# RMS squares summed on VectorE, and conv statistics on one summed tile in the second half's mixer

## The diff under test

It has four parts. In `norm2` ScalarE writes `u_hi` directly from `x` times the gain (before, over a tile in `sc` and a copy), VectorE makes `u_lo` from `x` by one operation per tile, the squares are placed between these, and VectorE adds the eight tiles of squares to two, which TensorE then sums. In the mixer, the taps are spread anew over the head steps. The four conv tiles are added to one before the mean, and the four tiles of squares to one before the variance, on VectorE. The variance's matmul moves from between two up blocks to within the first, before its seventh output tile. One of ScalarE's squares and three weight splits of VectorE move in order.

```diff
@@ -67,10 +67,10 @@
 NBLK = START + 4 * (FFN_A + FFN_B) + EVEN_A + EVEN_B + ODD_A + ODD_M + ODD_B + DEPTH * LAYER2
 
 
-TAP_PLAN = {1: ((0, 0, 3), (0, 3, 3)), 2: ((0, 6, 3), (0, 9, 3)), 3: ((0, 12, 3), (0, 15, 3)),
-            4: ((0, 18, 3), (0, 21, 3)), 5: ((0, 24, 3), (0, 27, 4)), 6: ((1, 0, 3), (1, 3, 3)),
-            7: ((1, 6, 3), (1, 9, 3)), 8: ((1, 12, 3), (1, 15, 3)), 9: ((1, 18, 3), (1, 21, 4)),
-            10: ((1, 25, 3), (1, 28, 3))}
+TAP_PLAN = {1: ((0, 0, 3), (0, 3, 3)), 2: ((0, 6, 3), (0, 9, 4)), 3: ((0, 13, 3), (0, 16, 4)),
+            4: ((0, 20, 3), (0, 23, 4)), 5: ((0, 27, 4), (1, 0, 3)), 6: ((1, 3, 3), (1, 6, 4)),
+            7: ((1, 10, 3), (1, 13, 4)), 8: ((1, 17, 3), (1, 20, 4)), 9: ((1, 24, 2), (1, 26, 2)),
+            10: ((1, 28, 2), (1, 30, 1))}
 
 
 PARAMS = [("c", 8), ("mod_b", NVEC * 8), ("ln_g", 48), ("ln_b", 48), ("chunkmask", 128), ("conv_w", 32), ("conv_b", 8),
...
@@ -553,31 +555,26 @@
                 gc = AT["norms2"][0] + 16 * which + 8 * l
 
                 def lead(q):
-                    act.wait_ge(xg_ready, cnt["uf"] + q + 1)
-                    nc.scalar.activation(u_hi[:, 2 * q:2 * q + 2, :], sc[:, UF + 2 * q:UF + 2 * q + 2, :],
-                                         ACT.Copy).then_inc(uhi_ready, 1)
-
-                if (l, which) == (1, 0):
-                    catch_up()
-                for q in range(4):
-                    if which and q == 1:
-                        catch_up()
                     act.wait_ge(x_ready, cnt["x"] + q + 1)
                     for m in (2 * q, 2 * q + 1):
-                        ins = nc.scalar.activation(sc[:, UF + m, :], x[:, m, :], ACT.Copy,
-                                                   scale=par[:, gc + m:gc + m + 1])
-                    ins.then_inc(xg_ready, 1)
-                    if which:
-                        lead(q)
-                    elif q:
-                        lead(q - 1)
-                if not which:
-                    lead(3)
-                cnt["uf"] += 4
-                cnt["x"] += 4
-                for q in range(4):
+                        ins = nc.scalar.activation(u_hi[:, m, :], x[:, m, :], ACT.Copy, scale=par[:, gc + m:gc + m + 1])
+                    ins.then_inc(uhi_ready, 1)
+
+                def square(q):
                     nc.scalar.activation(sc[:, Z + 2 * q:Z + 2 * q + 2, :], x[:, 2 * q:2 * q + 2, :],
                                          ACT.Square).then_inc(sq_ready, 1)
+
+                lead(0)
+                if (l, which) != (0, 0):
+                    catch_up()
+                lead(1)
+                square(0)
+                square(1)
+                lead(2)
+                square(2)
+                lead(3)
+                square(3)
+                cnt["x"] += 4
                 cnt["var"] += 1
                 act.wait_ge(var_ready, cnt["var"])
                 nc.scalar.activation(rstd[:, 0, :], mb[:, 1, 0:T], ACT.Sqrt, bias=col("eps6")).then_inc(std_ready, 1)
...
@@ -812,6 +809,8 @@
                     tick()
 
                 split_hi(g[0] + AHEAD)
+                act.wait_ge(bank_evac[(a[0] - 1) % 2], (a[0] - 1) // 2 + 1)
+                nc.scalar.activation(sc[:, 32:38, :], sc[:, 16:22, :], ACT.Square).then_inc(wsq_ready, 1)
                 act.wait_ge(rcol_ps, l + 1)
                 nc.scalar.activation(small[:, 8:10], mb[:, 0, 0:2], ACT.Copy).then_inc(rcol_ready, 1)
                 act.wait_ge(rcol_ready, l + 1)
...
@@ -822,9 +821,6 @@
                 ins.then_inc(bank_evac[a[0] % 2], 1)
                 tick()
 
-
-                act.wait_ge(bank_evac[(a[0] - 2) % 2], (a[0] - 2) // 2 + 1)
-                nc.scalar.activation(sc[:, 32:38, :], sc[:, 16:22, :], ACT.Square).then_inc(wsq_ready, 1)
                 for j in range(12):
                     split_hi(g[0] + AHEAD)
                     if j == 0:
...
@@ -1214,19 +1210,54 @@
 
             def norm2(l, which, scale=None, add=None):
 
-                for q in range(4):
+                gc = AT["norms2"][0] + 16 * which + 8 * l
+
+                def update(q):
                     if scale is not None:
                         x_update(q, scale, add)
-                    if which and q == 1:
-                        catch_up()
-                    if which:
-                        u_lo_pairs(q)
-                    elif q:
-                        u_lo_pairs(q - 1)
-                if not which:
-                    u_lo_pairs(3)
+
+                def rest(q):
+                    cnt["uhi"] += 1
+                    dve.wait_ge(uhi_ready, cnt["uhi"])
+                    for m in (2 * q, 2 * q + 1):
+                        ins = nc.vector.scalar_tensor_tensor(out=u_lo[:, m, :], in0=x[:, m, :], scalar=par[:, gc + m:gc + m + 1],
+                                                             in1=u_hi[:, m, :].bitcast(F32), op0=ALU.mult, op1=ALU.subtract)
+                    ins.then_inc(u_ready, 1)
+
+                def sum_squares(q):
+                    dve.wait_ge(sq_ready, cnt["sq"] + q + 1)
+                    ins = nc.vector.tensor_tensor(sc[:, Z:Z + 2, :], sc[:, Z:Z + 2, :], sc[:, Z + 2 * q:Z + 2 * q + 2, :], ALU.add)
+                    if q < 3:
+                        link(ins)
+                    else:
+                        ins.then_inc(sqsum_ready, 1)
+
+                update(0)
+                if which:
+                    rest(0)
+                    update(1)
+                    catch_up()
+                    rest(1)
+                    update(2)
+                    rest(2)
+                    update(3)
+                    sum_squares(1)
+                    sum_squares(2)
+                    rest(3)
+                else:
+                    update(1)
+                    rest(0)
+                    update(2)
+                    rest(1)
+                    update(3)
+                    rest(2)
+                    rest(3)
                     if scale is not None:
                         catch_up()
+                    sum_squares(1)
+                    sum_squares(2)
+                sum_squares(3)
+                cnt["sq"] += 4
                 cnt["std"] += 1
                 dve.wait_ge(std_ready, cnt["std"])
                 nc.vector.reciprocal(rstd[:, 0, :], rstd[:, 0, :]).then_inc(rinv_ready, 1)
...
@@ -1534,13 +1565,22 @@
 
                 for j in range(12):
 
+                    if j == 11:
+                        dve.wait_ge(tap_done, taken[0])
+                        link(nc.vector.tensor_tensor(sc[:, 32:34, :], sc[:, 28:30, :], sc[:, 30:32, :], ALU.add))
+                        nc.vector.tensor_tensor(sc[:, 32, :], sc[:, 32, :], sc[:, 33, :], ALU.add).then_inc(conv_ready, 1)
+                        split_lo(g[0] + AHEAD)
                     if j in (0, 2):
                         scaled_evac(prod)
                     elif j in (1, 3):
                         scaled_evac(gated)
                     else:
                         scaled_evac(sc[:, 2 * (j - 4):2 * (j - 4) + 2, :])
-                    step()
+                    if j < 11:
+                        step()
+                    else:
+                        a[0] += 1
+                        g[0] += 1
                     if j == 0:
 
                         dve.wait_ge(wstd_ready, l + 1)
...
@@ -1569,7 +1609,9 @@
                 cm = mb[:, 0, 0:T].unsqueeze(1).broadcast_to([P, 4, T])
                 nc.vector.scalar_tensor_tensor(out=sc[:, 28:32, :], in0=cm, scalar=-D / 512, in1=sc[:, 28:32, :],
                                                op0=ALU.mult, op1=ALU.add).then_inc(czc_ready, 1)
-                split_lo(g[0] + AHEAD)
+                dve.wait_ge(csq_ready, l + 1)
+                link(nc.vector.tensor_tensor(sc[:, 36:38, :], sc[:, 36:38, :], sc[:, 38:40, :], ALU.add))
+                nc.vector.tensor_tensor(sc[:, 36, :], sc[:, 36, :], sc[:, 37, :], ALU.add).then_inc(csum_ready, 1)
                 dve.wait_ge(cstd_ready, l + 1)
                 link(nc.vector.reciprocal(rstd[:, 1, :], rstd[:, 1, :]))
                 for q in range(2):
...
@@ -1577,7 +1619,7 @@
                     nc.vector.scalar_tensor_tensor(out=sc[:, o:o + 2, :], in0=sc[:, o:o + 2, :], scalar=(512 / D) ** 0.5,
                                                    in1=rstd[:, 1, :].unsqueeze(1).broadcast_to([P, 2, T]),
                                                    op0=ALU.mult, op1=ALU.mult).then_inc(cn2_ready, 1)
-                split_lo(g[0] + 1 + AHEAD)
+                split_lo(g[0] + AHEAD)
                 g[0] += 2
                 ph[0] += 1
                 dve.wait_ge(sig_ready, 6 * l + 1)
...
@@ -1590,6 +1632,7 @@
                     ins = nc.vector.tensor_tensor(sc[:, 2 * q:2 * q + 2, :], v2(acc[:, q, :]), sc[:, 2 * q:2 * q + 2, :],
                                                   ALU.mult)
                     ins.then_inc(m1_ready, 1)
+                split_lo(g[0] - 1 + AHEAD)
                 split_lo(g[0] + AHEAD)
```

(42 more changed lines are left out.)

## The computation

```python
def rms_norm_2(x, g, eps=1e-6):
    xf = x.astype(jnp.float32)
    y = xf * lax.rsqrt(jnp.mean(xf * xf, axis=-1, keepdims=True) + eps)
    return (y * g.astype(jnp.float32)).astype(x.dtype)

def second_block(x, p, ...):
    for i in range(DEPTH):                                   # DEPTH = 2
        h = x + 0.5 * swiglu_2(rms_norm_2(x, norm_ffn1[i]), w_ffn1_in[i], w_ffn1_out[i])
        u = rms_norm_2(h, norm_mix[i])
        q, k, v, c, g = jnp.split(u @ w_in[i], splits, axis=-1)
        ...
        y_attn = window_attention(q, k, v, sink[i], rel_bias) @ w_attn_out[i]     # 8 heads
        c_val, c_gate = jnp.split(c, 2, axis=-1)             # 512 channels each
        c = c_val * jax.nn.sigmoid(c_gate)
        c = depthwise_conv(c, conv_w[i], conv_b[i])          # 31 taps
        c = jax.nn.silu(layer_norm_2(c, conv_ln_g[i], conv_ln_b[i]))
        y_conv = c @ w_conv_out[i]
        g_attn, g_conv = jnp.split(jax.nn.sigmoid(g), 2, axis=-1)
        h = h + (g_attn * y_attn + g_conv * y_conv) @ w_o[i]
        h = h + 0.5 * swiglu_2(rms_norm_2(h, norm_ffn2[i]), w_ffn2_in[i], w_ffn2_out[i])
        x = h + (p[i] @ w_pe_proj[i]) * jax.nn.sigmoid(rms_norm_2(h, norm_pe[i]) @ w_pe_gate[i])
    return x
```

## Where the time went without the edit

| | |
|---|---|
| time, median of 3 runs | 2439.32 us (2436.96 to 2441.08) |
| the profiled execution | 2437.39 us, its span 2435.6 us |
| mean granted TensorE clock | 0.979 |
| busy: TensorE matmul (PE) | 2318.8 us, 95% |
| busy: VectorE (DVE) | 1627.3 us, 67% |
| busy: ScalarE (ACT) | 1193.0 us, 49% |
| chain that ended last, by engine | PE 72%, DVE 13%, ACT 8%, DMA 5%, issue 2% |

### One profiled run, no edit

How to read it: one execution, slowest core, us unless ns; L and a number is a source line. 1 busy time by engine, 2 the same in 40 slices (tenths; PEclk the granted TensorE clock), 3 DMA queues, 4 the chain that set the end, 5 groups by cost and what they waited for, 6 DMA issues and landing times.

```text
span 2435.6 us, 40862 instructions
## 1 busy us (share of the span) xinstructions
PE 2318.8 (95%) x16908; PEld 2184.8 (90%) x16908; DVE 1627.3 (67%) x1661; ACT 1193.0 (49%) x1230; POOL 182.7 (8%) x185
## 2 busy tenths in 40 slices
PE   4999889999999989999899999999999999999999
PEld 4997888799799777898799988999989999889999
DVE  5987786796589876845555469755455545985555
ACT  2443545455345345454454455565355535556534
POOL 0110000010011100000022000012001200001200
PEclk9999899999999999999899999999989999999999
DMA  8995434586478752545445542454544553334553
GB/s 339 357 357 200 167 121 144 193 337 232 173 273 357 276 188 105 191 173 189 158 179 183 179 139 104 139 190 177 185 143 173 178 184 140 120 139 173 174 188 126
DMA packets 75938, 471.55 MB, mean 194 GB/s; under 512 B 8707, under 2 KB 8963, under 8 KB 27580
## 3 DMA queue, kind: packets, MB, share of 16 engines
q1 hardware_dynamic: 53136, 383.80, 43.2%
q0 software_dynamic: 18976, 68.71, 7.5%
q10 hardware_dynamic: 3724, 17.56, 1.9%
HBM read 468.97 MB, written 1.06 MB: 193 GB/s over the span
## 4 chain that ended last, share of the span: by engine, by line
PE 72%; DVE 13%; ACT 8%; DMA 5%; issue 2%; ACTq 0%; SPq 0%; DVEq 0%
PE ab L1706 48%; PE acc L1706 9%; PE acc L1826 8%; DVE wlo L969 4%; ACT whi L417 3%; DMA raw<-stream 3%; PE mb L2052 2%; DVE sc L1529 1%; PE mb L1924 1%; DMA par<-params 1%; PE mb L1877 1%; DMA modmem<-mods 1%; DVE u_lo L1148 1%; ACT sc L567 1%; DVE rstd L1166 1%
## 5 line engine op out<-in xcount | busy, mean ns | idle before, releaser
L1706 PE MATMUL ab<-u_hi,whi 128*128 128x256 f32 x3664 | 1057.3, 289 | 30.5 <-DVE u_lo L1148 23.2
L1706 PE MATMUL ab<-u_lo,whi 128*128 128x256 f32 x3664 | 1047.4, 286 | 0.0
L1706 PE MATMUL ab<-u_hi,wlo 128*128 128x256 f32 x3664 | 1046.9, 286 | 0.0
L969 DVE TENSOR_TENSOR wlo<-raw,whi 128x2048 fp32r<-128x2048 f32 x361 | 825.0, 2287 | 323.3 <-ACT whi L417 321.7
L417 ACT ACTIVATE whi<-raw 128x2048 fp32r<-128x2048 f32 x361 | 688.5, 1910 | 534.2 <-DMA raw<-stream 338.7
L1706 PEld LDWEIGHTS ab<-u_hi,whi 128*128 128x128 f32 x3664 | 714.5, 195 | 47.8 <-issue 29.3
L1706 PEld LDWEIGHTS ab<-u_lo,whi 128*128 128x128 f32 x3664 | 714.7, 195 | 0.3
L1706 PEld LDWEIGHTS ab<-u_hi,wlo 128*128 128x128 f32 x3664 | 714.2, 195 | 0.0
L1706 PE MATMUL acc<-h_hi,whi 128*128 128x256 f32 (+1 forms) x1032 | 293.4, 284 | 8.1 <-DVE sc L1590 3.5
L1706 PE MATMUL acc<-h_lo,whi 128*128 128x256 f32 (+1 forms) x1032 | 292.0, 283 | 0.0
L1706 PE MATMUL acc<-h_hi,wlo 128*128 128x256 f32 (+1 forms) x1032 | 292.0, 283 | 0.0
(11 more groups left out here) (318 smaller groups left out, 2046.6 us busy)
## 6 DMA issues: line engine op xcount, KB each, us to landing
raw<-stream SPq DMA_DIRECT2D x365, 1024.0 KB, 4.8
modmem<-mods POOLq DMA_DIRECT2D x128, 512.0 KB, 6.1
sc<-lnrows ACTq DMA_DIRECT2D x5, 1024.0 KB, 4.7
sc<-start ACTq DMA_DIRECT2D x4, 1024.0 KB, 16.4
gateb<-gaterows ACTq DMA_DIRECT2D x6, 512.0 KB, 4.1
hank<-toep POOLq DMA_DIRECT2D x8, 192.0 KB, 4.2
x<-xT ACTq DMA_DIRECT2D x1, 1024.0 KB, 31.3
x<-xn ACTq DMA_DIRECT2D x1, 1024.0 KB, 4.9
```

Of the source, the lines that this page charges most:

```text
L969: nc.vector.tensor_tensor(wlo[:, n % RAW, :], raw[:, n % RAW, :], whi[:, n % RAW, :].bitcast(F32), ALU.subtract).then_inc(lo_ready, 1)
L1706: ins = nc.tensor.matmul(out, l, r, start=first and i == 0, stop=last and i == 2, skip_group_check=True)
```

## Measured

New time over old: 0.9851, so faster.

| | before | after |
|---|---|---|
| time, median | 2440.2 us (2436.96 to 2441.81, 4 runs) | 2403.66 us (2402.62 to 2403.79, 4 runs) |
| span of the profiled execution | 2435.6 us | 2401.8 us |
| TensorE matmul busy | 2318.8 us | 2284.2 us |
| VectorE busy | 1627.3 us | 1651.8 us |
| ScalarE busy | 1193.0 us | 1174.7 us |

The ratio is 0.9851, 95% interval 0.9834 to 0.9868: the kernel is faster by 32 to 41 us. The two profiled spans differ by 33.8 us. TensorE lost 34.6 us of busy time, VectorE has 24.5 us more.

The account below looks back on a forecast made before the run. The prediction took TensorE's matmuls to bound the kernel's second half. Savings of 20.7 us (sums of squares), 5 (waits for u_lo) and 6 (mixer), about 31 us, gave 2408 us, range 2399 to 2423.

Parts of the forecast that it names:

- Sums of squares: At each of eight RMS norms, TensorE's sum of squares falls from 3.45 us to about 0.9, removing 20.7 us in all.
- the forecast's own counter-case: VectorE, in order, reaches sums late: TensorE waits 3 us per norm, head steps stall 5 us; 2447 us; slower, chance 0.03.
- the additions end ahead of the first block's last matmuls: At the norms, VectorE's three adds of 0.7 us each should end before TensorE's last matmuls of the first block.
- Waits for u_lo: TensorE's ten waits for remainder tiles, 13.0 us, lose about 5 us, most in the norm behind layer 0's last stage.
- Mixer: Relieved last head steps and shorter conv mean and variance sums save net 3 us per layer, 6 us in all.
- The mean: Conv mean in the mixer, waiting 1.8 us for the last taps and taking 1.99 us, comes about 2 to 3 us earlier.
- two more taps in six head steps: Six earlier head steps take 0.8 us more each; VectorE falls about 2 us behind, one TensorE wait may grow 0.8 us.
- The variance's wait inside the up block: In the mixer's up block, the variance waits 1 to 2 us for ScalarE's squares and two adds.
- the 1.8 us wait for the gated product: In the mixer, TensorE's wait for line 1590's product, 1.8 us, shrinks.

## Review

### Why the prediction was right, and which of its terms were off

The forecast was 2408 us, 31 us faster; measured were 2403.66 us, 36.5 us faster by the medians (32 to 41 by the interval) and 33.8 us by the profiled spans. The main cause was the one named: TensorE is the bound at the RMS norms of the second stack, and what it no longer does or waits for there comes off the time. With the norm's change alone the kernel was 30.7 us faster than before.

**Sums of squares: 20.7 us forecast, 18.1 measured.** Each sum fell from 3.45 to 0.86 us. With the squares summed by TensorE again and all else changed, the kernel took 17.8 us more, and its trace has the cost in seven norms, 2.6 us each. In the eighth, layer 1's first, the forecast's own counter-case came true in small: VectorE works its instructions in order, its additions stood behind a 2.3 us weight split, and TensorE waited 1.8 us for them.

```profile
1803.99 2.28 DVE L965 TENSOR_TENSOR wlo<-raw,whi 128x2048 fp32r<-128x2048 f32 x1
1806.19 2.14 DVE L1229 TENSOR_TENSOR sc<-sc 128x512 f32<-128x512 f32 x3
```

This is the timeline of VectorE in layer 1's first norm after the change: the split, then the three additions of 0.7 us. With the additions put ahead of the split, and nothing else changed, that norm was 1.6 us shorter. The forecast said that the additions end ahead of the first block's last matmuls; that was true in seven norms of eight. The additions' length was as read: the Trainium skill's "VectorE: DVE Perf Modes", under "The TRN2 errata", states that an f32 tensor_tensor of N elements takes (N+151)/0.96 ns, 691 ns for 512, and the trace shows 0.7 us for each, so it agrees.

**Waits for u_lo: about 5 us forecast, 9.7 measured.** This term was the most mis-sized. The waits themselves fell by 4.3 us, from 13.0 to 8.7, half of it in layer 1's first norm where most was forecast. But the time fell by more: the feed-forward stages each became 0.8 us shorter, 3.0 us in four, and layer 1's first norm 6.7 us, though its sum gained nothing. The cause named, ScalarE writing u_hi in one step, is right for the first part: with two steps put back, each feed-forward stage took its 0.8 us again, and the kernel some 4 to 6 us. Of the 6.7 us it explains 2.4.

The other 4.3 us came with the new order and with the clock. What the clock is worth shows in the kernel in which TensorE sums the squares itself, with all else changed, as its sums are those of before: this norm took 42.29 us in it and 48.85 before. TensorE's last wait for u_lo ended 4.0 us sooner, counted from the start of that stretch. The 24 records behind that wait and the sum then took 2.6 us less: 5.49 us for the 24 before, 0.23 us each, against 0.12 at full clock. The granted clock had fallen to 0.50 before, behind 3.5 us without a record; with the squares summed by TensorE it stayed at 1.00. With the whole change it fell again, to 0.96 in the mean, but at no cost, as TensorE waited for the additions afterwards. The forecast had read the wait and not the slow matmuls behind it. The Trainium skill's "TensorE: Matmul & The Clock Gate", under "What's actually happening", says of this gate that "the default state is throttled, and activity releases the throttle"; the trace agrees, in that the level was 0.98 from 1811 to 1813 us, when TensorE did nothing, and 0.50 in the 3 us behind.

Why the remainders came so late before can be read from ScalarE's timeline of the kernel before. L567 scales a pair of tiles, L557 rounds a pair to u_hi:

```profile
1811.50 0.91 ACT L567 ACTIVATE sc<-x,par 128x256 f32<-128x256 f32 x2 [0.42 <-DVE x L1244]
1812.31 0.61 ACT L557 ACTIVATE u_hi<-sc 128x512 fp32r<-128x512 f32 x1
1815.01 0.91 ACT L567 ACTIVATE sc<-x,par 128x256 f32<-128x256 f32 x2 [2.09 <-DVE x L1244]
1815.82 0.61 ACT L557 ACTIVATE u_hi<-sc 128x512 fp32r<-128x512 f32 x1
```

ScalarE scaled the next pair before it rounded the one ahead of it. So each u_hi waited for VectorE's update of the next pair, VectorE waited 1.5 us for each u_hi, and the first three u_lo came 3.5 us apart. After, with u_hi written at once, they came 2.3 and 2.1 us apart. No run put this order alone back.

**Mixer: 6 us forecast, 6.1 measured.** The mixer's stages became 2.6 and 3.5 us shorter. With the norm's change alone they were already 0.4 and 1.5 us shorter, though nothing in them had changed, so only 4.2 us seem to be left for the mixer's own parts. The traces show that this is too little. The table gives the length of each stage and the mean granted clock in 38 us of it, from 22 us behind its start, where the first heads are; each line is one execution.

| kernel | layer 0, us | clock | layer 1, us | clock |
|---|---|---|---|---|
| before | 155.2 | 0.91 | 155.2 | 0.91 |
| the norm's change alone | 154.8 | 0.96 | 153.7 | 0.96 |
| the whole change | 152.5 | 0.91 | 151.7 | 0.91 |
| the whole change, but squares summed by TensorE | 151.6 | 0.91 | 151.1 | 0.96 |
| the whole change, but additions ahead of the split | 151.2 | 0.96 | 152.5 | 0.91 |
| the whole change, but u_hi in two steps | 150.1 | 0.96 | 151.7 | 0.91 |
| the whole change, but old tap plan | 153.7 | 0.96 | 152.7 | 0.96 |
| the whole change, but conv statistics on four tiles | 154.8 | 0.91 | 153.3 | 0.96 |

The third to the sixth kernel have the same mixer, and yet its stage took 150.1 to 152.5 us: 152.0 in the mean where the clock was 0.91, 150.8 where it was 0.96. So 1.2 us per layer go with the clock and not with the mixer's code, as much as the norm's change by itself seemed to give the mixer. Held against kernels at the same clock, the mixer's own parts are worth an estimated 3.2 us per layer (155.2 against 152.0) to 3.4 (154.2 against 150.8), 6.4 to 6.9 us in all, somewhat more than forecast. What decides which of the two clocks a mixer gets stays open.

The two parts help only together. At equal clock over the first heads the new tap plan without the summed tiles gave 0.4 us per layer, the summed tiles with the old plan 1.0, both 3.2 to 3.4. The mean was forecast 2 to 3 us earlier. Counted from the mixer's start its first matmul came 0.2 us earlier in layer 0 and 1.1 in layer 1, and its result 1.5 and 2.4 us earlier, since its own length fell from 1.99 to 0.7 us; in the three other kernels with the same mixer its first matmul came 0.2 to 2.6 us earlier. So this step was too hopeful in most of the traces. VectorE, with two more taps in six head steps, held up the first head: TensorE's wait for the normalised scores, 1.0 us over both layers before and 2.1 with the old plan and all else changed, is 3.7 with the new one. The variance's wait inside the up block, 1.2 us per layer, came as forecast, and the 1.8 us wait for the gated product ended.

The sum came near for the right main reason, with errors both ways: the sums of squares 2.6 us too much, the waits for u_lo with the slow matmuls behind them 4.7 too little, the mixer right within what the clock moves it. The forecast's terms add up to 31.7 us and the measured ones to 34.5; that they are so near is partly luck, as the first error takes back half of the second. Those 34.5 us are 18.1, 9.7, 6.1 and 0.6 behind the mixers; less the 0.7 us by which the first sum came later they make the 33.8 us of the profiled spans. The rest of the distance to 36.5 us lies between the medians and the profiled spans (2.7 us), which is of the size of the spread between runs of one kernel: seven runs of the kernel before spanned 2433.4 to 2439.9 us.

### What to carry to other kernels

When one engine is the bound, a reduction that another engine can do first is worth its full matmul time at each place where the helper is done ahead of the need, and nothing where its additions stand behind a long instruction in its own order; ask that at every place, not once. A wait in front of a matmul stream can have a second price, the granted clock of what follows: look at the length of the records behind the wait, not only at the wait, and count them where nothing later ends last. Two changes that relieve the same path should be timed each without the other; here the new tap plan gave 0.4 us per layer by itself, the summed conv tiles 1.0, and both together over 3. And before a stage's difference is put down to a change, see how far the stage moves between kernels that have it in common, and at which granted clock: here it was 2.4 us.

### What the runs showed of the hardware

- Plain f32 matmuls are dear here: two records, 0.43 us for 128x128 by 256 columns (16 records in 3.45 us), against 0.12 us for the rounded fp32r form. Three additions of 0.7 us on VectorE replaced 2.6 us of TensorE.
- Two remainders of 256 columns by scalar_tensor_tensor took 0.88 us where one tensor_tensor of 512 took 0.69; leaving out ScalarE's second step more than paid for it: with it put back the kernel was 4 us slower by the medians.
- In the same stretch of layer 1's first norm the mean granted clock was 0.86 before, 0.96 after, 0.92 with u_hi in two steps, and 1.00 both with TensorE's own sums and with the additions ahead of the split. Ahead of this norm's block TensorE waited the same 2.1 us for u_lo in the last two and in the kernel after, where the clock fell and in the others not, so such a wait alone does not decide it.
- Mixer stages of the same code ran with a mean clock of 0.91 or 0.96 over their first heads, and took 152.0 or 150.8 us in the mean.
